# Expert blocks of 32 rows on four column tiles, with the down product one block behind

**Profiler page.** The page is one execution under the profiler, slowest core; times in us unless marked ns, Lnnn a source line. Parts: engine busy times, 40 slices in busy tenths (PEclk is TensorE's granted clock), DMA queues, the critical chain, the costliest instruction groups (busy, mean ns, idle before and its releaser), DMA issues.

```text
span 1386.6 us, 19232 instructions
## 1 busy us (share of the span) xinstructions
PE 1093.3 (79%) x7142; PEld 703.2 (51%) x7143; DVE 478.7 (35%) x885; ACT 362.1 (26%) x733; POOL 100.9 (7%) x96
## 2 busy tenths in 40 slices
PE   1698878988893699999999358799986588998880
PEld 0476665555443355545555147696644344544440
DVE  0661314665243122222222384215824122221123
ACT  1432104557211112212221241304732121211111
POOL 2100001000102000000000224320000000000001
PEclk9899989999996799999999767899997799999995
DMA  9813558998917497997989452218105799999963
GB/s 302 272 48 124 211 227 262 276 299 269 326 71 285 155 368 296 405 354 258 386 325 386 139 171 61 91 61 297 53 3 212 249 398 361 405 390 402 387 239 106
DMA packets 82984, 344.21 MB, mean 248 GB/s; under 512 B 9707, under 2 KB 38457, under 8 KB 60407
## 3 DMA queue, kind: packets, MB, share of 16 engines
q1 hardware_dynamic: 62646, 293.47, 56.7%
q0 software_dynamic: 9568, 25.94, 6.1%
q10 hardware_dynamic: 10720, 24.13, 5.7%
HBM read 315.56 MB, written 27.97 MB: 248 GB/s over the span
## 4 chain that ended last, share of the span: by engine, by line
PE 56%; DMA 18%; DVE 12%; issue 5%; ACT 4%; ACTq 2%; POOL 1%; SPq 1%; DVEq 0%; POOLq 0%
PE bank L913 14%; PE bank L775 9%; DMA big<-hbuf 8%; PE bank L927 8%; PE bank L864 6%; DMA ring<-in_w_up_dram 6%; PE bank L773 5%; PE bank L853 3%; DMA ring<-in_w_mod_dram 3%; PE bank L746 3%; PE bank L728 3%; PE bank L814 2%; PE bank L886 2%; ACTq L1225 1%; DVE big L1704 1%
## 5 line engine op out<-in xcount | busy, mean ns | idle before, releaser
L913 PE MATMUL bank<-ring,big 128*64 128x256 f32 x1344 | 313.4, 394 | 31.1 <-DMA ring<-in_w_up_dram 26.6
L915 PE MATMUL bank<-ring,big 128*64 128x256 f32 x1344 | 313.4, 394 | 0.0
L913 PEld LDWEIGHTS bank<-ring,big 128*64 128x64 f32 x1344 | 190.5, 143 | 155.7 <-issue 65.4
L915 PEld LDWEIGHTS bank<-ring,big 128*64 128x64 f32 x1344 | 190.5, 143 | 0.0
L775 PE MATMUL bank<-ring_parts,h_t_parts 128*128 128x384 f32 (+3 forms) x512 | 151.5, 376 | 25.8 <-DVE ring_parts L543 18.1
L1215 ACT ACT_TABLE_LOAD x42 | 53.9, 1283 | 339.3 <-issue 282.6
L775 PEld LDWEIGHTS bank<-ring_parts,h_t_parts 128*128 128x128 f32 x512 | 102.2, 208 | 40.1 <-issue 28.6
L1704 DVE TENSOR_TENSOR big<-big,bank 64x256 f32<-64x256 f32 x84 | 35.5, 423 | 193.2 <-ACT big L1215 191.9
L746 PE MATMUL bank<-cst,h_tok 128*128 128x128 f32 x368 | 58.7, 307 | 48.3 <-DVE h_tok L1258 39.9
L775 PE MATMUL bank<-ring_parts 128*128 128x384 f32 (+3 forms) x256 | 95.6, 374 | 0.0
L864 PE MATMUL bank<-ring,h_t 128*128 128x512 f32 x192 | 83.3, 593 | 0.8 <-ACT h_t L1158 0.8
(11 more groups left out here) (199 smaller groups left out, 1486.0 us busy)
## 6 DMA issues: line engine op xcount, KB each, us to landing
ring<-in_w_gate_dram SPq DMA_DIRECT2D x32, 2048.0 KB, 12.7
ring<-in_w_up_dram SPq DMA_DIRECT2D x32, 2048.0 KB, 18.1
ring<-in_w_mod_dram SPq DMA_DIRECT2D x24, 2048.0 KB, 16.7
ring<-in_w_down_dram SPq DMA_DIRECT2D x16, 2048.0 KB, 18.7
h_t<-in_w_down_dram SPq DMA_DIRECT2D x8, 2048.0 KB, 13.2
h_tok<-in_w_down_dram SPq DMA_DIRECT2D x8, 2048.0 KB, 14.2
big<-hbuf ACTq DMA_DIRECT2D x50, 256.0 KB, 9.5
hbuf<-big ACTq DMA_DIRECT2D x84, 128.0 KB, 7.1
```

The source lines that it names most:

```text
L913: pe.matmul(gu[half][0:64, 0:256], hgt[:, k, :], wg[:, k, cols], start=(k == 0), stop=(k == KD - 1), tile_position=(0, 0))
L915: mm = pe.matmul(gu[half][64:128, 0:256], hgt[:, k, :], wu[:, k, cols], start=(k == 0), stop=(k == KD - 1), tile_position=(0, 64))
```

**Timings so far.**

- median of 3 runs: 1398.48 us (1394.35 to 1399.38)
- profiled execution, its own time: 1388.46 us
- its span in the profile: 1386.6 us
- mean granted TensorE clock: 0.901 of full speed
- TensorE matmul busy: 1093.3 us (79%)
- VectorE, ScalarE, GpSimd busy: 478.7 us (35%), 362.1 us (26%), 100.9 us (7%)
- HBM read, written: 315.56 MB, 27.97 MB
- chain that ended last: PE 56%, DMA 18%, DVE 12%, issue 5%, ACT 4%

**Reference program.**

```python
def hier_moe(h, wr_g, br_g, wr_e, br_e, w_gate, w_up, w_down):
    ...
    g_sel = jnp.argmax(g_logits, axis=-1)                  # one group of four
    ...
    top_val, top_idx = lax.top_k(e_in, TOP_K_IN_GROUP)     # two experts in it
    w_top = jax.nn.softmax(top_val, axis=-1) * p_grp
    expert_id = g_sel[:, None] * EXPERTS_PER_GROUP + top_idx
    ...
    for e in range(N_EXPERTS):
        hid = jax.nn.silu(h @ w_gate[e]) * (h @ w_up[e])
        y = y + (hid @ w_down[e]) * combine[:, e:e + 1].astype(h.dtype)
    return y
```

**Change tried.** Blocks have 32 rows. The gate and up products of a block run on four column tiles of 32 (gate columns 0 to 255, gate 256 to 511, and the same of up), all in one pass over the eight parts of the contraction; Silu and the multiplication work on 64 partitions by 256, and the down product on four column tiles of 256 output columns each. TensorE multiplies a block's gate and up, turns the rows of the next one, then does the down product of the block before and turns its own hidden values. The ScalarE queue stores each result by four transfers of 256 columns; the loop runs over pairs of blocks, the number of blocks is made even, and the wait for the row transfers is on those of two blocks earlier, with a counter for each parity. Results are stored one block of `hbuf` lower than their inputs were. SyncE's waits for free slots follow the new counters. Some semaphores of other stages are merged.

```diff
-BLOCK = 64
+BLOCK = 32
...
-MAX_BLOCKS = 2 * N_TOK // BLOCK + N_EXP
+MAX_BLOCKS = 2 * N_TOK // BLOCK + 2 * N_EXP
...
-        hgt = carve(512).rearrange("p (k r) -> p k r", k=KD)
-        sg = carve(512)
-        hid = carve(512)
-        hidt = carve(256).rearrange("p (k r) -> p k r", k=4)
-        y_ring = carve(Y_BUFS * 512)
+        hgt = carve(KD * BLOCK).rearrange("p (k r) -> p k r", k=KD)
+        sg = carve(256)
+        hid = carve(256)
+        hidt = carve(4 * BLOCK).rearrange("p (k r) -> p k r", k=2)
+        y_ring = carve(Y_BUFS * 256)
...
-                sp.wait_ge(hg_first[l], 16)
+                sp.wait_ge(ends_moved[l], 32)
                 load_weights(l, "w_down", 3, 3)
                 with sp.Fori(0, N_EXP // 4 - 1) as four:
                     for v in range(4):
                         end = sp.value_load(counts_i[0:1, bass.ds(4 * four + (2 * N_EXP + v), 1)], min_val=1,
                                             max_val=MAX_BLOCKS)
-                        sp.wait_ge(gu_full[l], 2 * end)
+                        sp.wait_ge(gu_full[l], end)
                         load_weights(l, "w_gate", 4 * four + (v + 2), (v + 2) % 4)
                         load_weights(l, "w_up", 4 * four + (v + 2), (v + 2) % 4)
-                        sp.wait_ge(y_full[l], end)
+                        sp.wait_ge(y_full[l], end + 1)
                         load_weights(l, "w_down", 4 * four + (v + 4), v)
...
-                t_bank, gu, ht, yb = bank[0], (bank[1], bank[4]), (bank[2], bank[5]), bank[3]
+                t_bank, gu, ht, yb = bank[0], bank[1], bank[2], bank[3]
                 def turn_rows(g):
...
                                           ident[0:BLOCK, 0:BLOCK])
                     mm.then_inc(hgt_full[l], 1)
-                def turn_hidden(g, half):
-                    pe.wait_ge(hid_ready[l], 2 * g + (half + 1))
+                def turn_hidden(g):
+                    pe.wait_ge(hid_ready[l], g + 1)
                     pe.sem_inc(pe_steps, 1)
                     for k in range(2):
-                        mm = pe.transpose(ht[half][:, k * BLOCK:(k + 1) * BLOCK],
-                                          hid[0:BLOCK, 256 * half + k:256 * half + 256:2], ident[0:BLOCK, 0:BLOCK])
+                        mm = pe.transpose(ht[:, 2 * k * BLOCK:2 * (k + 1) * BLOCK], hid[0:2 * BLOCK, k:256:2],
+                                          ident[0:2 * BLOCK, 0:2 * BLOCK])
                     mm.then_inc(hidt_full[l], 1)
+                def down(wd):
+                    for m in range(4):
+                        for j in range(4):
+                            mm = pe.matmul(yb[32 * j:32 * j + 32, 0:256], hidt[:, m % 2, BLOCK * (m // 2):BLOCK * (m // 2 + 1)],
+                                           wd[:, m, 256 * j:256 * j + 256], start=(m == 0), stop=(m == 3),
+                                           tile_position=(0, 32 * j))
+                    mm.then_inc(y_full[l], 1)
                 for b in range(6):
                     last = [k for k in made if place[k][0] == b][-1]
                     emptied(pe, last)
                 pe.wait_ge(routed[l], 1)
                 turn_rows(0)
-                with pe.Fori(0, N_EXP // 4) as four:
+                def first_half(g, v):
+                    wg, wu = [expert_weights(s, 8) for s in expert_slots(l, v)[:2]]
+                    pe.wait_ge(hgt_ready[l], g + 1)
+                    for k in range(KD):
+                        for j, w in enumerate((wg, wg, wu, wu)):
+                            mm = pe.matmul(gu[32 * j:32 * j + 32, 0:256], hgt[:, k, :],
+                                           w[:, k, 256 * (j % 2):256 * (j % 2) + 256], start=(k == 0),
+                                           stop=(k == KD - 1), tile_position=(0, 32 * j))
+                    mm.then_inc(gu_full[l], 1)
+                    turn_rows(g + 1)
+                def down_before(g, v):
+                    pe.wait_ge(hidt_ready[l], g)
+                    down(expert_weights(expert_slots(l, v)[2], 4))
+                def weights_landed(four, v):
+                    slots = expert_slots(l, v)
+                    for s in slots[:2]:
+                        pe.wait_ge(slot_in[s], 32 * four + 16 * (filled[s] + v // 2 + 1))
+                def expert(four, v, last):
+                    more = pe.value_load(counts_i[0:1, bass.ds(4 * four + v, 1)], min_val=1, max_val=N_TOK // BLOCK)
+                    first = pe.value_load(counts_i[0:1, bass.ds(4 * four + (N_EXP + v), 1)], min_val=0,
+                                          max_val=MAX_BLOCKS)
+                    end = pe.value_load(counts_i[0:1, bass.ds(4 * four + (2 * N_EXP + v), 1)], min_val=1,
+                                        max_val=MAX_BLOCKS)
+                    s = expert_slots(l, v)[2]
+                    pe.wait_ge(slot_in[s], 16 * four + 16 * (filled[s] + 1))
+                    pe.sem_inc(pe_steps, 1)
+                    with pe.Fori(0, more) as i:
+                        first_half(first + i + 1, v)
+                        down_before(first + i + 1, v)
+                        turn_hidden(first + i + 1)
+                    if not last:
+                        weights_landed(four + (v + 1) // 4, (v + 1) % 4)
+                        first_half(end, (v + 1) % 4)
+                    down_before(end, v)
+                    if not last:
+                        turn_hidden(end)
+                weights_landed(0, 0)
+                first_half(0, 0)
+                pe.sem_inc(y_full[l], 1)
+                turn_hidden(0)
+                with pe.Fori(0, N_EXP // 4 - 1) as four:
                     for v in range(4):
-                        n_blocks = pe.value_load(counts_i[0:1, bass.ds(4 * four + v, 1)], min_val=1, max_val=8)
-                        first = pe.value_load(counts_i[0:1, bass.ds(4 * four + (N_EXP + v), 1)], min_val=0,
...
+                        expert(four, v, False)
+                for v in range(4):
+                    expert(N_EXP // 4 - 1, v, v == 3)
                 n_all = pe.value_load(counts_i[0:1, 3 * N_EXP:3 * N_EXP + 1], min_val=1, max_val=MAX_BLOCKS)
-                pe.wait_ge(y_ready[l], n_all)
+                pe.wait_ge(y_ready[l], n_all + 1)
                 pe.wait_ge(hgt_ready[l], n_all + 1)
...
+                n_pairs = act.value_load(counts_i[0:1, 3 * N_EXP + 1:3 * N_EXP + 2], min_val=1, max_val=MAX_BLOCKS // 2)
                 act.wait_ge(scattered[l], 32 * nt)
                 for g in range(HG_AHEAD):
-                    act.dma_start(hg_ring[0:BLOCK, g * D:(g + 1) * D], hbuf[g * BLOCK:(g + 1) * BLOCK, :]
-                                  ).then_inc(rows_moved[l] if g else hg_first[l], 16)
-                act.wait_ge(rows_moved[l], 48)
-                act.sem_inc(rows_ok[l], HG_AHEAD - 1)
+                    act.dma_start(hg_ring[0:BLOCK, g * D:(g + 1) * D], hbuf[(g + 1) * BLOCK:(g + 2) * BLOCK, :]
+                                  ).then_inc(ends_moved[l] if g < 2 else rows_moved[g % 2][l], 16)
                 act.wait_ge(hgt_full[l], 1)
-                act.copy(hgt[:, :, :], bank[0][:, :].rearrange("p (k r) -> p k r", k=KD)).then_inc(hgt_ready[l], 1)
-                with act.Fori(0, n_all) as g:
...
+                act.copy(hgt[:, :, :], bank[0][:, 0:KD * BLOCK].rearrange("p (k r) -> p k r", k=KD)
+                         ).then_inc(hgt_ready[l], 1)
+                with act.Fori(0, n_pairs) as pair:
+                    for j in range(2):
+                        g = 2 * pair + j
+                        act.wait_ge(gu_full[l], g + 1)
+                        act.activation(sg[0:2 * BLOCK, :], bank[1][0:2 * BLOCK, 0:256], ACT.Silu).then_inc(sg_ready[l], 1)
+                        act.wait_ge(hgt_full[l], g + 2)
+                        act.copy(hgt[:, :, :], bank[0][:, 0:KD * BLOCK].rearrange("p (k r) -> p k r", k=KD)
+                                 ).then_inc(hgt_ready[l], 1)
+                        act.wait_ge(rows_moved[j][l], 80 * pair + 16)
+                        act.sem_inc(rows_ok[l], 1)
+                        act.wait_ge(y_ready[l], g + 1)
+                        for q in range(4):
+                            act.dma_start(hbuf[bass.ds(g * BLOCK, BLOCK), 256 * q:256 * q + 256],
+                                          y_ring[BLOCK * q:BLOCK * (q + 1), bass.ds(((g + 3) % Y_BUFS) * 256, 256)]
+                                          ).then_inc(rows_moved[j][l], 16)
+                        act.dma_start(hg_ring[0:BLOCK, bass.ds((g % HG_AHEAD) * D, D)],
+                                      hbuf[bass.ds((g + 1 + HG_AHEAD) * BLOCK, BLOCK), :]).then_inc(rows_moved[j][l], 16)
+                act.wait_ge(y_ready[l], n_all + 1)
+                for q in range(4):
+                    act.dma_start(hbuf[bass.ds(n_all * BLOCK, BLOCK), 256 * q:256 * q + 256],
+                                  y_ring[BLOCK * q:BLOCK * (q + 1), bass.ds(((n_all + 3) % Y_BUFS) * 256, 256)]
```

(111 more changed lines are left out.)

8 lines of the change are left out of this document (3 added, 5 removed).

**Predicted.** TensorE was taken to bound layer 0's expert stage and weight streaming layer 1's; 1398 - 25 - 5 = 1368, predicted as 1370 us, 8 times in 10 between 1346 and 1402.

**After the run.** The kernel now needs 9.0% more time.

The changed kernel takes 1523.65 us (median of 4 runs, 1518.49 to 1525.65) against 1398.53 us before: a ratio of 1.0896, 95% interval 1.0861 to 1.093. The profiled execution took 1523.48 us; its span is 1521.6 us, 135.0 more than before (the profiled execution before took 1388.46 us, 10 less than its median, so the spans differ by more than the medians do).

A forecast was written before the change was run, and what follows sets the result against it.

The forecast's parts named there:

- the sum: Whole kernel: 1398 less 25 us for layer 0 and 5 us for layer 1, giving 1368.
- The block time: Expert stage, 32-row block: gate and up 3.5 us, down 1.8, row transposes 0.7 to 1.0, hidden 0.5; 6.6 in all.
- Four column tiles run together: TensorE's expert products: four tiles of 256 columns run together in about 0.22 to 0.24 us, judged from the modulation product.
- The waits between blocks: TensorE in the expert stage: 6.6 us of work a block was taken as 7.0 with waits.
- ScalarE's queue, the stated way to a slower kernel: Expert stage: five transfers take 3.0 us of every 7 and might set the pace; about 1410 us; any slower result 0.14.
- The pace of 8.0 us a block: Layer 0 if ScalarE's queue sets the pace: 320 us, 15 more, and a kernel time of about 1410 us.
- The number of blocks: Expert stages: 40 blocks in layer 0 from evenly spread remainders, 280 us; about 24 in layer 1, 168 us of TensorE.
- 25 had been forecast: Layer 0's expert stage: 280 us after the change against about 305 before, 25 us less.
- 5 less had been forecast: Layer 1's expert stage, bound by DMA: fewer row bytes and an earlier last expert, less smaller packets' cost, save 5 us.

**Why the prediction was wrong.**

**The main cause.** The measured loss of 125 us is for the most part the zero fill of the row buffer in DRAM, whose layout the change altered: 544 rows a transfer from 68 partitions of SBUF instead of 576 rows from 64. DMA share fell to about 0.33 behind a fill (0.99 before), the modulation weights queued behind it, and TensorE waited 113.7 us for them, 32.0 before. With the fill laid out from 32 partitions and nothing else altered the kernel took 1434.79 us, 89 less than the changed kernel's 1523.65. That the number of DMA engines is what counts, and that it follows the largest divisor up to 16 of the partitions, rests on three layouts of the same bytes: 32, 68 and 34 partitions (divisors 16, 4, 2) took 1434.79, 1523.65 and 1587.89 us (the last in a single run). No view here shows the engines one by one, but the DMA share, a mean over 16 engines, stood level at 0.25 behind a fill from 68 partitions and at 0.14 behind one from 34, and four and two busy engines would give 0.25 and 0.125. The Trainium skill's page "DMA: Bandwidth & Descriptors", section "Why a DMA increments its semaphore by 16 and not by 1", says that the slowest dimension of both access patterns decides and that the largest count up to 16 that divides both is taken; the order of the three times and the two levels of the share agree.

**What the prediction left out.** It looked for the effect only in the two expert stages. The fill's line had changed with the block size, and its transfers ran where DMA had no room (share 0.99 in that stretch before), but it had no term in the sum. This is the step that failed. It cost 89 us, of the 125 us of loss and of the 154 by which the forecast of 1370 us was missed; the waits below are most of the rest.

**The block time: right.** A block of 32 rows was put at 6.6 us of TensorE work, 7.0 with waits. Undisturbed blocks come every 6.44 us, with 3.66 us for gate and up and 1.93 for the down product. Four column tiles run together at 256 columns as the modulation product suggested at 512.

**The waits between blocks: wrong.** This second step failed too. The prediction allowed 0.4 us a block. In layer 0 the 40 blocks took 313.9 us from the first result's copy to the last, 8.0 each: 40.1 us of gaps ahead of gate and up, and 18 us of blocks at a lowered clock behind them. The gaps have two causes, and both come from the new structure of TensorE's program, in which each expert's code holds the block twice, once in the loop and once written out ahead of the next expert.

- At each jump back of the loop over four experts TensorE idled 7.0 to 8.9 us. The branch itself took 5.8 to 6.5 us of sequencer time, where no branch of that loop took over 0.23 us in the kernel before; the end of each gap is the register reads of the next point. In the expert stages 32 and 33 instruction packets were moved, 3 and 4 before: the body, about twice as long, is fetched again in each round. With that loop written out, and the fill mended, the long gaps were gone and the kernel took 1397.88 us, 36.9 less than with the fill mended alone. The Trainium skill's page "Runtime: NRT & Kernel Launch", section "Instruction fetch mechanics", says that code is brought in by blocks of 16 KiB, sequentially, and that a taken branch to code outside the present window stalls for a fetch; the trace agrees in both, with 0.52 MB in 32 packets and the longest gaps, four of 7.0 to 8.9 us, at the jumps back.
- The three counts of each expert are read into registers when TensorE has next to nothing queued (a read takes 0.3 us, with its address and its check 0.7 to 0.8); the kernel before read two, behind a down product of about 3.5 us that was still running. With these reads moved ahead of the down product the kernel went from 1397.88 to 1381.19 us, and the unexplained gaps ahead of gate and up fell to 0.4 us in layer 0 and none in layer 1, from 21.4 and 21.6 us. Gaps of 5.2 and 4.4 us in all came up ahead of the down products in their place.

**ScalarE's queue, the stated way to a slower kernel: not what happened.** It was priced at 0.6 us for each of five transfers, read from stores twice as wide on twice the partitions. The small stores took 0.33 us to issue and the row load 0.34, and undisturbed blocks kept to 6.44 us. The pace of 8.0 us a block that was named for this case did come, by the gaps.

**The number of blocks: right in layer 0, wrong in layer 1.** Layer 0 has the 40 foreseen. Layer 1 has 34 and not 24: in the code that counts blocks the first threshold of the table is -1 and the scan adds one more, so that every expert gets two blocks at least. The forecast of 40 left this out as well, so that it came true is in part luck. Its 34 blocks at 6.44 us are 219 us, as much as the 18 old ones at 12.2 (220 us); TensorE gained no slack there, and every gap weighed.

**What was right in the direction.** With the fill, the jumps and the register reads mended, layer 0's stage was 24.0 us shorter than in the original, where 25 had been forecast, and the kernel took 1381.19 us, 1.2% less than the original (ratio 0.9885, 0.986 to 0.9909), so 11 us over the forecast. Layer 1's was 6.2 us longer, where 5 less had been forecast; it waited 25.4 us for weights, as it had before (23.5 us). What the least of two blocks for an expert costs there was not tried. The stage times come from one profiled execution of each kernel; these two differ by 5.8 us where the medians differ by 15.7, so a stage is known to a few us only.

**What to carry to other kernels.**

Go through a diff for every transfer whose shape follows the constant that was changed, however far from the stage in question, and look at how its outermost count divides: 68 partitions in place of 64 cost more than the whole change could gain. When a loop body on TensorE grows, compare the instruction packets of the stage in both profiles, and write the loop out, or keep the body small, if they rise. Register reads belong behind work that is still queued: two reads behind a down product of 3.5 us left no gap, three while gate and up ran left up to 0.7 us, and three with next to nothing queued 0.6 to 2.8 us.

**What the runs showed of the hardware that was not expected.**

- In the stretches with a fill of 2176 KB from SBUF to DRAM and the weights queued behind it, DMA share was 0.23 with the fill from 34 partitions, 0.33 to 0.36 from 68, and over 0.9 from 32. At their level parts the first two stood at 0.14 (44 GB/s) and 0.25 (66 GB/s).
- A jump back over the longer loop body held TensorE's sequencer 5.8 to 6.5 us in the branch, with DMA at a share of 0.74 to 0.92 around it, and left gaps of 7.0 to 8.9 us; the same code written out left 0.6 to 1.8 us at the same places, register reads among them. In the kernel before, the branch over the shorter body took at most 0.23 us.
- Behind 20 of the 24 gaps of 1.7 us and more in the changed kernel the next gate and up products took 5.2 to 6.6 us instead of 3.66. From 713 to 720 us, with one such block of 5.35 us behind a gap of 2.33, the granted clock was 0.76 on average, between the two levels of 1.2 and 2.4 GHz. Behind a gap of 2 us the 1.7 us lost this way nearly double its cost.
- ScalarE's queue issued a store of 32 partitions by 1 KB in 0.33 us and one of 64 by 2 KB in 0.51 (medians).
